# First token tile's decay rows and first gate weights moved from the gated-delta stage into its preparation stage

**Profile.** How to read it: one execution, slowest core, us unless ns; L and a number is a source line. 1 busy time by engine, 2 the same in 40 slices (tenths; PEclk the granted TensorE clock), 3 DMA queues, 4 the chain that set the end, 5 groups by cost and what they waited for, 6 DMA issues and landing times. The chain is left out here.

```text
span 1737.2 us, 30518 instructions
## 1 busy us (share of the span) xinstructions
PE 1638.4 (94%) x12363; PEld 1306.2 (75%) x12363; DVE 652.9 (38%) x1090; ACT 313.4 (18%) x600; POOL 571.6 (33%) x727
## 2 busy tenths in 40 slices
PE   7999999988869999998999988999999999999994
PEld 6888785546659999887874536888888888888871
DVE  1472003437536765271233564322222222222255
ACT  0010002435431222214000101111111111111122
POOL 3110000320024433000000031766666666666641
PEclk9999998999989999999999989999999999999997
DMA  6576614002020010234953353999999999999986
GB/s 220 188 244 218 199 49 177 12 13 74 25 61 13 13 38 1 56 101 149 365 217 117 127 199 114 366 375 387 381 390 387 381 386 384 371 378 382 385 335 230
DMA packets 116705, 369.41 MB, mean 213 GB/s; under 512 B 19501, under 2 KB 41149, under 8 KB 99596
## 3 DMA queue, kind: packets, MB, share of 16 engines
q1 hardware_dynamic: 94404, 320.52, 50.0%
q0 software_dynamic: 22224, 47.83, 8.0%
HBM read 333.49 MB, written 51.10 MB: 221 GB/s over the span
## 5 line engine op out<-in xcount | busy, mean ns | idle before, releaser
L2355 PE MATMUL PS<-w_gu,moe_xt 128*96 128x128 f32 x2048 | 383.9, 274 | 0.0
L2354 PE MATMUL PS<-moe_xt,w_gu 128*128 128x96 f32 x1920 | 348.3, 263 | 3.5 <-DVE moe_xt L2530 3.5
L2354 PEld LDWEIGHTS PS<-moe_xt,w_gu 128*128 128x128 f32 x1920 | 294.5, 193 | 3.6 <-issue 3.6
L2355 PEld LDWEIGHTS PS<-w_gu,moe_xt 128*96 128x96 f32 x2048 | 254.7, 165 | 0.0
L2271 POOL DMA_INDIRECT scratch_expert_rows<-moe_y,moe_scol x192 | 197.4, 1028 | 127.5 <-issue 52.7
L350 PE MATMUL PS<-XT,in_w 128*128 128x260 f32 x1024 | 229.3, 385 | 4.8 <-PEq L2669 4.8
L350 PEld LDWEIGHTS PS<-XT,in_w 128*128 128x128 f32 x1024 | 194.6, 191 | 37.8 <-issue 8.2
L2264 POOL DMA_INDIRECT rows<-scratch_h,gather_index x180 | 188.0, 1044 | 91.5 <-POOL gather_index L2257 52.8
L2368 PE MATMUL PS<-w_d,moe_ht 128*32 128x256 f32 x3072 | 179.0, 381 | 0.4 <-issue 0.4
L2536 DVE TENSOR_TENSOR moe_h<-moe_sg,PS 96x128 f32<-96x128 f32 x64 | 18.1, 283 | 339.9 <-ACT moe_sgt L2447 339.9
L2368 PEld LDWEIGHTS PS<-w_d,moe_ht 128*32 128x32 f32 x3072 | 93.6, 110 | 61.1 <-issue 0.5
(11 more groups left out here) (463 smaller groups left out, 2040.7 us busy)
## 6 DMA issues: line engine op xcount, KB each, us to landing
w_gu<-in_w_exp_gate SPq DMA_DIRECT2D x64, 1024.0 KB
w_gu<-in_w_exp_up SPq DMA_DIRECT2D x64, 1024.0 KB
w_d<-in_w_exp_down SPq DMA_DIRECT2D x64, 1024.0 KB, 7.4
in_w<-in_w_in SPq DMA_DIRECT2D x16, 1024.0 KB, 6.5
scratch_expert_rows<-br_zero SPq DMA_DIRECT2D x4, 4096.0 KB
OT<-scratch_expert_rows SPq DMA_DIRECT2D x23, 512.0 KB, 7.4
OT<-in_cache_sb_k SPq DMA_DIRECT2D x24, 256.0 KB, 3.2
OT<-in_cache_sb_v SPq DMA_DIRECT2D x24, 256.0 KB, 2.9
```

Of the source, the lines that this page charges most:

```text
L2354: nc.tensor.matmul(col_major, WG[w][:, j, k, P:2 * P], xt[b][:, k, :], start=first, stop=False)
L2355: nc.tensor.matmul(row_major, xt[b][:, k, :], WG[w][:, j, k, 0:P], start=False, stop=False)
```

**Starting point.**

| what | value |
| --- | --- |
| median of 3 runs | 1739.84 us (1738.65 to 1742.14) |
| profiled execution | 1738.89 us, span in the trace 1737.2 us |
| TensorE busy | 1638.4 us, 94% of the span |
| VectorE, ScalarE, GpSimd busy | 652.9, 313.4, 571.6 us |
| preparation stage ends, gated-delta stage begins | about 497 us into the span |

**Reference program.**

```python
gc = jnp.cumsum(g.reshape(B, N, C, H).transpose(1, 0, 3, 2), axis=-1)
decay = jnp.exp(jnp.where(tril, gc[..., :, None] - gc[..., None, :], -jnp.inf))
kk = jnp.einsum('nbhid,nbhjd->nbhij', kc * bc, kc) * decay
a_mat = jnp.eye(C) + jnp.where(strict, kk, 0.0)
sol = lax.linalg.triangular_solve(a_mat, rhs, left_side=True, lower=True, unit_diagonal=True)
...
*_, gates = _split(x @ w_in, IN_SPLITS)     # 3 * 1024 columns
g_sb, g_gdn, g_mem = _split(jax.nn.sigmoid(gates), (D_MODEL, D_MODEL, D_MODEL))
```

**Patch.** The buffer `E` now lives through both stages. In the preparation stage SyncE reads tile 0's decay rows back, spread over the partitions, and then loads the gated-delta stage's first gate weights into the buffer that the memory keys and values leave free. VectorE does the eight subtractions of tile 0 between the last normalisation and the copies of transposed rows; ScalarE does the exponential after its first such copy. The gated-delta stage starts tile 0 with the key matrix, its two gate buffers change places (as do those of the sample stage that follows), and the transposes of the key matrix stand after one gate product, the second gate product following them.

```diff
@@ phase_gdn_prep, SyncE
             sp.wait_ge(s_row, 32)
+            for o in range(2):
+                sp.dma_start(g.E[:, 4 * o:4 * o + 4, :].rearrange("p c i -> p (c i)"),
+                             g.decay_dram[o, 0].partition_broadcast(P)).then_inc(s_sp, 16)
+            sp.wait_ge(s_o, MH)
+            c = GT0 + G_PREP * P
+            sp.dma_start(g.GW[1], filler.w[:, :, c:c + 256]).then_inc(s_gw, 16)
+            sp.wait_ge(s_gw, 16)
@@ phase_gdn_prep, VectorE, after the normalisation of queries and keys
+            dve.wait_ge(s_sp, 32)
+            for sl in range(H):
+                h = 2 * (sl % 4) + sl // 4
+                ins = nc.vector.tensor_scalar(g.E[:, sl, :], g.E[:, sl, :], g.GC[:, h:h + 1], 0.0, ALU.subtract, ALU.min)
+            ins.then_inc(s_df, 1)
             for n in range(0, 2 * NT, 2):
@@ phase_gdn_prep, ScalarE
                 nc.scalar.activation(dst[:, n % NT, :], g.PS[:, 2 + n % 4, :], ACT.Copy).then_inc(s_cpa, 1)
+                if n == 1:
+                    act.wait_ge(s_df, 1)
+                    nc.scalar.activation(g.E[:, :, :], g.E[:, :, :], ACT.Exp).then_inc(s_dc, 1)
@@ phase_gdn
-        filler = GateFiller(nc, g, x, "gdn", G_PREP, G_GDN, 0)
+        filler = GateFiller(nc, g, x, "gdn", G_PREP, G_GDN, 0, ready=1, bufs=g.GW[::-1])
@@ phase_gdn, TensorE
             key_products(KKB(0), 0, CG + 4, "kk_done")
-            filler.products(pe, 2)
+            filler.products(pe, 1)
             mask_transposes(0)
+            filler.products(pe, 1)
@@ phase_gdn, VectorE
             def key_matrix(t):
-                dve.wait_ge(s["decay_ready"], t + 1)
+                if t:
+                    dve.wait_ge(s["decay_ready"], t)
...
-            decay_differences(0)
             key_matrix(0)
@@ phase_gdn, ScalarE
-            decays(0)
             filler.copies(act, 2)
@@ phase_gdn, SyncE
-            spread(0)
             filler.load(sp)
             spread(1)
@@ phase_sample
-        filler = GateFiller(nc, g, x, "smp", G_PREP + G_GDN, G_SMP, 2, ready=1)
+        filler = GateFiller(nc, g, x, "smp", G_PREP + G_GDN, G_SMP, 2, ready=1, bufs=g.GW[::-1])
```

More of the change, by code:

```diff
@@ L868, in phase_gdn_prep @@
         scores_bank = g.PS[:, 0:2, :].rearrange("p b (t m) -> p (b t) m", m=NM)
-        s_row = g.sem("decay_rows_stored")
+        s_row, s_sp, s_df, s_dc = (g.sem(n) for n in ("decay_rows_stored", "decay_rows_spread", "decay_diff_ready", "first_decay_ready"))
+        s_gw = g.sem("gdn_gate_w_loaded")
         filler = GateFiller(nc, g, x, "prep", 0, G_PREP, 4, bufs=[g.GW[0], gw[:, :].rearrange("p (k n) -> p k n", k=KC)])
@@ L1100, in phase_gdn @@
         sb = lambda n, sh: ctx.enter_context(nc.sbuf_tensor("gdn_" + n, sh, F32))
-        E, MS0, Y, X, QK = (sb(n, [P, H, P]) for n in ("E", "MF", "Y", "X", "QK"))
+        E = g.E
+        MS0, Y, X, QK = (sb(n, [P, H, P]) for n in ("MF", "Y", "X", "QK"))
         MT, XT, MS = ([sb(f"{n}{i}", [P, H, P]) for i in range(2)] for n in ("MT", "XT", "MS"))
@@ L1256, in decay_differences @@
             def decay_differences(t):
-                dve.wait_ge(s["rows_spread"], 32 * (t + 1))
+                dve.wait_ge(s["rows_spread"], 32 * t)
                 for sl in range(H):
@@ L1369, in decays @@
             def decays(t):
-                act.wait_ge(s["diff_ready"], t + 1)
+                act.wait_ge(s["diff_ready"], t)
                 nc.scalar.activation(E[:, :, :], E[:, :, :], ACT.Exp).then_inc(s["decay_ready"], 1)
-            decays(0)
             filler.copies(act, 2)
@@ L1434, in spread @@
             def spread(t):
-                if t:
-                    sp.wait_ge(s["qk_ready"], t)
+                sp.wait_ge(s["qk_ready"], t)
                 for o in range(2):
@@ L1440, in spread @@
                                  g.decay_dram[o, t].partition_broadcast(P)).then_inc(s["rows_spread"], 16)
-                sp.wait_ge(s["rows_spread"], 32 * (t + 1))
-            spread(0)
+                sp.wait_ge(s["rows_spread"], 32 * t)
             filler.load(sp)
@@ L2743, in build @@
                     g.EGL, g.GCT = gb("EGL", [P, NT, 4]), gb("GCT", [NT * H, P])
+                    g.E = gb("decay_rows", [P, H, P])
                     phase_gdn_prep(nc, g, x)
```

**Effect.** The kernel now needs 0.55% less time.

The changed kernel takes 1732.52 us, the median of five runs (1731.99 to 1734.03), beside 1742.04 us for the kernel before in the same comparison (1738.65 to 1744.42). The ratio is 0.9945, with a 95% interval from 0.9931 to 0.9959, which is 7.1 to 12.0 us. The forecast was 1731.6 us.

A forecast was written before the change was run, and what follows sets the result against it. The prediction took a wait for data, not an engine, to bound the kernel around the change. The gated-delta stage gives 10.1 us and preparation pays 1.9, net 8.2, for 1731.6 us, range 1728.8 to 1735.2.

The forecast's parts named there:

- Where the bound lies: Start of the gated-delta stage: bound by a wait for data, TensorE idle for 9.97 us; afterwards bound by TensorE.
- either alone would keep TensorE waiting: Start of the gated-delta stage: gate weights and decay rows form two chains almost equally long, so both must move at once.
- The 11.8 us from the stage's start to the first product of the inversion: Gated-delta stage after the change: 1.2 + 4.4 + 1.0 + 4.4 + 0.8 us, down from 21.95, giving 10.1 us.
- The three smaller terms: Start of the gated-delta stage: key products 1.2 us, transposes of the key matrix 1.0, copy with its signals about 0.8.
- The 1.9 us by which the preparation stage would grow: End of the preparation stage: subtractions, 1.66 us, and exponential, 1.06 us, stand ahead of copies the transposes wait for.
- the forecast 8.2: Net gain in us: 10.1 won in the gated-delta stage minus 1.9 paid in the preparation stage.
- The spread and the load cost nothing: Preparation stage: the early spread and the 1 MB load lie where TensorE has other work, costing nothing.
- The way to a slower kernel: Early traffic delays preparation's gate weights some 5 us at two loads; GpSimd stretches the key matrix: 1746.7 us.
- The stages behind simply start earlier: Stages behind the gated-delta start: they simply start earlier, so the net 8.2 us remains.

**Why the prediction was right, and where its steps missed.**

The main cause of the gain is that TensorE no longer waits at the start of the gated-delta stage: 9.97 us of idle time before its first gate product are gone, and the first product of the tile's matrix inversion stands 9.84 us into the stage instead of 21.91. Those 12.07 us have three parts. The first gate product begins 1.09 us after the key products and not 11.13: 10.04 us. Behind the old wait the two gate products took 9.07 us, where two in a row took 7.28 us in the variants that had their weights early: 1.79 us, which is the price of the lower clock. The new order, transposes between the two gate products, gave 0.24. The windows of the kernel before, in the wait and on the gate products behind it (window, length, busy time of TensorE, its weight loads, VectorE, ScalarE and GpSimd, granted clock, DMA share, GB/s):

```profile
501.90:508.20 6.30, 0.00 (x0) 0.00 (x0) 5.02 (x17) 1.06 (x1) 1.16 (x1) 0.50 0.76 228
508.20:511.90 3.70, 3.68 (x9) 2.91 (x10) 3.27 (x2) 0.00 (x0) 3.70 (x2) 0.50 0.56 182
511.90:519.00 7.10, 6.27 (x34) 5.32 (x32) 0.79 (x2) 0.77 (x2) 1.82 (x1) 1.00 0.00 0
```

Two chains made that wait, and both ended 11.2 us into the stage: the first gate weights, issued only 5 us in, behind the spread of the decay rows, and the chain from those rows to the masked key matrix. The weights are the larger of the two, since two gate products stood behind them. With the weights moved alone the stretch from the store of the decay rows to the store of the state became 6.2 us shorter, of 8.8 us for the whole change, and the kernel took 1737.13 us beside 1740.66 before (ratio 0.9976, interval 0.9964 to 0.9987). With the decay rows moved alone it took 1740.33 us (ratio 0.9995, interval 0.9986 to 1.0003). Both together gave 0.9945 (0.9931 to 0.9959). That is more than the two gains added, 8.8 us against 6.2 + 0.8 by the marks, though the far ends of the three intervals would still allow a plain sum.

- **Where the bound lies: right.** The prediction said that the start of the gated-delta stage is bound by a wait for data and would be bound by TensorE afterwards. In the trace after, TensorE is busy for 9.29 of the stage's first 9.90 us, at a granted clock of 1.00, and the key matrix and its mask end together with the first gate product.

- **The decay rows and the gate weights have to be moved together, as "either alone would keep TensorE waiting": right as a statement on waits, wrong in what it suggested.** TensorE did wait, 2.65 us with the weights alone moved and 5.21 us with the decay rows alone. But the two halves are far from equal. The weights cost nothing in the preparation stage, and once they are ready the two gate products, 7.3 us, run beside the decay chain and hide most of it: 6.2 us by the marks. The decay rows bring about 0.8 us alone and 2.6 us on top of the weights by the same marks, as most of what they win is paid in the preparation stage. By the medians the second step is worth 4.6 us; what of that lies in other stages is open.

- **The 11.8 us from the stage's start to the first product of the inversion: mis-sized, it measured 9.84.** The term that was too large is the gate product. The prediction took 4.4 us for each of the two, the distance between the starts of two in the preparation stage (480.65 and 485.01 us), where other products of about 1 us stand between them; here the transposes begin 3.61 us after the first, and the second takes 3.67. The three smaller terms measured 2.56 us in sum, 0.4 less than assumed. So the stage won 12.07 us, not 10.1.

- **The 1.9 us by which the preparation stage would grow: mis-sized, it measured 3.24.** The mechanism was right in the main: the subtractions stand ahead of VectorE's last copies, and TensorE's last transposes wait for those and begin 1.82 us later. A wait for ScalarE, whose exponential the prediction also counted, doesn't show: TensorE's wait ended with VectorE's copy, and it was busy from there on. With the same work placed where VectorE and ScalarE are idle, the stage was back at 101.26 us (before 101.21) with nothing else changed. What the sum left out is the clock. Here are the windows of that stretch in the changed kernel (the second lies in part within the third):

```profile
493.00:496.00 3.00, 0.32 (x3) 0.34 (x3) 3.00 (x11) 1.16 (x3) 0.00 (x0) 0.86 0.00 0
495.70:498.50 2.80, 2.80 (x14) 2.80 (x15) 1.13 (x2) 1.41 (x3) 0.00 (x0) 0.50 0.00 0
496.00:500.50 4.50, 3.02 (x16) 2.78 (x14) 1.52 (x3) 1.72 (x5) 0.00 (x0) 0.72 0.00 0
500.50:510.40 9.90, 9.29 (x57) 7.80 (x57) 7.84 (x12) 2.05 (x3) 8.46 (x4) 1.00 0.36 108
```

  TensorE waited 2.68 us for a copy, where it had waited 1.11 before, and the granted clock fell: it was 0.50, its lower level of 1.2 GHz, over the 2.8 us in which most of the transposes ran, and 0.72 on the mean over 4.5 us. The last 16 transposes took 3.33 us instead of 1.94: 1.4 us, as large as the miss of 1.3. In the variant without the longer wait the clock stayed at 1.00 and they took 1.94 us. The Trainium skill, "TensorE: Matmul & The Clock Gate", section "What's actually happening", puts it as "the default state is throttled, and activity releases the throttle"; by that rule a new wait of TensorE can also make the work behind it slower, and the trace agrees with its 0.72.

- **The two misses nearly cancel**: 12.07 - 3.24 = 8.83 us against the forecast 8.2. That the time of 1732.52 us lies so near the forecast 1731.6 is luck in part: it rests on that cancellation, on later stages giving some of it back, and on the kernel before having measured 1742.04 us in the comparison and not the 1739.84 from which the forecast was taken.

- **"The spread and the load cost nothing": right.** The variant that does both early, but the arithmetic elsewhere, has a preparation stage of the old length. The way to a slower kernel, in which the early traffic holds up the preparation stage's own weights and GpSimd's work beside VectorE stretches the key matrix, did not come about: the key matrix took 2.16 us and its mask 1.22, as before.

- **"The stages behind simply start earlier": wrong by 2.4 us in the traces.** The output projection stage, far behind, took 83.1 us in both traces of the kernel before and 85.5 us or so in every trace of the changed one. The granted clock was low at its start, 0.75 and then 0.50 over 4 us, after the same 2.2 us of idle TensorE, which made its products 1.7 us longer, and low again at its end, for 0.8 us more. No line of the change lies there. Its cause isn't settled.

**What to carry to other kernels.**

When two chains start a stage, price each by what still waits when only the other is moved, and look at what hides what: here the transfer that feeds a long run of TensorE work was worth most, as the arithmetic chain could run beside that work. Work moved forward to another stage should go where its engines are idle and no chain passes; the same nine operations cost 3.2 us ahead of the last copies and nothing 17 to 19 us earlier, between gate products. And a wait of TensorE should be priced with the clock behind it: the one added here cost 1.4 us in that way where the wait itself grew by 1.6, and the long one removed gave back 1.8 us on top of its own length.

**What the runs showed of the hardware that was not expected.**

A wait of TensorE of 2.65 us at a granted clock of 1.00 was followed by 3.90 us at 0.53 and 3.80 us at 0.58, in the kernel with only the weights moved: the price fell on the transposes (1.82 us, not 1.06) and on the first product (2.04, not 1.13), so it appears in the work behind the wait and not in the wait. In the kernel before, with its wait of 9.97 us, the clock was already at 0.50 in the last 6.3 us of the wait. Yet a wait of 2.2 us at the barrier ahead of the output projection stage was followed by 1.00 in both traces of the kernel before and by 0.75 and then 0.50 in the changed one.

VectorE's subtraction of the masked key matrix from the identity is far slower beside GpSimd's mask products. This is what the trace of the kernel before answers for that line (duration in ns: least, median, most):

```profile
L1286 DVE TENSOR_TENSOR gdn_XT<-ident,gdn_MF x4: 1210/1210/3249, 508.3 to 645.8; 128x1024 f32<-128x1024 f32 x4
```

The one of 3.25 us is tile 0's, while GpSimd works on two mask products for 6.67 us; in the later tiles one such product takes it 2.36 us. Both inputs lie in SBUF, and the Trainium skill, "GPSIMD Engine Reference", section "1. Specifications", says that GpSimd shares its SBUF interfaces with VectorE and contends with it when the instruction has two SBUF inputs; the trace agrees, 3.25 us against 1.21. Being in the same stretch is not enough, though: VectorE's own mask product just before, also with two SBUF inputs, began 0.04 us ahead of GpSimd's and took 1.22 us, while for tile 1 it began 1.08 us behind one of GpSimd's and took 2.35. In the variant with the weights alone moved this operation stands between the transposes and the first product and holds it up; in the changed kernel it is hidden under the second gate product.

Stages that no variant touches differ from run to run and from kernel to kernel: the rows were stored at 395.28 to 400.55 us in the eight traces. A difference of a few microseconds is therefore better read between two marks in the timeline than from two total times.
